# One block for all stages, and second-layer work moved from VectorE to ScalarE and GpSimd

## The diff under test

KeyLatents now gives its instructions as functions that run in the same block as the other three stages, and one set of semaphores counts the weight blocks through all stages (`base`, `used_base`). The banks of its last tiles are placed so that the first slab of the queries can use banks 0 to 3. The first four weight blocks of the queries are loaded once the low parts of x are made, and no longer wait for the last squares; ScalarE rounds blocks 0 to 3 and VectorE makes their low parts inside the last steps of KeyLatents; TensorE multiplies blocks 0, 1 and 2 there. The steps that bring the tokens' factors across (diagonal, spread, pick) stand some blocks later. In the second layer the squares of rows become one ScalarE activation and one VectorE reduction for each of five slabs, where VectorE had eight products with sums, the values weighed by the probabilities are copied out by ScalarE, and GpSimd adds the sink to the sum and raises it to the power -1.

```diff
...
+        self.counted = counted
+        if follows is None:
+            self.loaded = [nc.alloc_semaphore(f"weights_loaded{r}") for r in range(self.raw_depth)]
+            self.hi_made, self.lo_made, self.used = (nc.alloc_semaphore(f"weights_{n}") for n in ("hi_made", "lo_made", "used"))
+            self.loads, self.base, self.used_base = [0] * self.raw_depth, 0, 0
+        else:
+            self.loaded, self.hi_made, self.lo_made, self.used = follows.loaded, follows.hi_made, follows.lo_made, follows.used
+            self.loads = [loads + len(range(r, len(follows.blocks), follows.raw_depth)) if r < follows.raw_depth else loads
+                          for r, loads in enumerate(follows.loads)]
+            self.base = follows.base + len(follows.blocks)
+            self.used_base = follows.used_base + (len(follows.blocks) if follows.counted else 0)
...
-            TURNED, KEYS_TURNED = 6, 4
+            TURNED = 6
+            tile_bank = lambda t: (t + 1) % 3 * 2
+            keys_bank = lambda half: TURNED + 1 - half
...
-                sp.wait_ge(x_squared, NT)
-                queries.load_early(sp)
+                for n in range(queries.ws.early):
+                    if n == TOGETHER * D // (PER_BLOCK * BANK):
+                        sp.wait_ge(x_squared, NT)
+                    queries.ws.start_load(sp, n)
                 sp.wait_ge(consts_loaded, 16 * CONSTS)
...
                 def turn_kr(half, tiles):
+                    pe.wait_ge(c_lo_made, NT - 2 + half)
...
-                    if t == NT - 1:
-                        pe.wait_ge(c_copied, NT - 2)
-                        turn_kr(0, range(NT // 2))
-                turn_kr(1, range(NT // 2, NT - 1))
+                turn_kr(0, range(NT // 2))
+                pe.wait_ge(c_copied, NT - 1)
+                queries.multiply(pe, 0)
+                queries.multiply(pe, 1)
                 turn_c(NT - 1)
-                turn_kr(1, range(NT - 1, NT))
-            @block.scalar
-            def _(act):
+                queries.multiply(pe, 2)
+                turn_kr(1, range(NT // 2, NT))
+            def scalar(act):
...
                 square_x(7)
+                act.wait_ge(bank_full, NT - 1)
+                queries.ws.round(act, 0)
+                queries.ws.round(act, 1)
                 round_c(6)
                 take_c(7)
                 round_kr(0)
+                queries.ws.round(act, 2)
+                queries.ws.round(act, 3)
                 round_c(7)
                 round_kr(1)
...
                 norm_c(6)
+                queries.ws.rest(dve, 0)
+                queries.ws.rest(dve, 1)
                 rest_c(6)
                 mean_c(7)
+                rest_kr(0)
                 norm_c(7)
+                queries.ws.rest(dve, 2)
                 dve.wait_ge(kr_normed, NT)
                 rotate(dve, nc.vector, NT - 1)
-                rest_kr(0)
+                queries.ws.rest(dve, 3)
                 rest_c(7)
                 rest_kr(1)
+            self.sync, self.gpsimd, self.tensor, self.scalar, self.vector = sync, gpsimd, tensor, scalar, vector
+            self.bank_full, self.c_copied, self.c_lo_made, self.kr_lo_made = bank_full, c_copied, c_lo_made, kr_lo_made
...
-            at(0, "diagonal", 0)
-            at(2, "spread", 0)
-            at(4, "pick", 0)
+            at(3, "diagonal", 0)
+            at(4, "spread", 0)
+            at(6, "pick", 0)
...
             def bank(kind, i):
-                return banks[:, 0:SUB, :] if kind == "gate" else banks[:, SUB:, :] if kind == "c" else banks[:, turn_bank(i):turn_bank(i) + 2, :]
+                if kind == "q":
+                    first = 2 * i if i < 2 else turn_bank(i)
+                    return banks[:, first:first + 2, :]
+                return banks[:, SUB:, :] if kind == "gate" and i == 0 else banks[:, 0:SUB, :]
...
             def sync(sp):
+                sp.wait_ge(earlier.bank_full, NT)
...
+            def multiply(pe, n):
+                s, kind, i, k, kt = plan[n]
+                ws.wait_split(pe, n)
+                out = bank(kind, i)
+                if k == 0 and kind == "gate":
+                    if i == 1:
+                        pe.wait_ge(q_copied, 2)
+                    if i == 0:
+                        pe.wait_ge(earlier.kr_lo_made, 2)
+                        pe.wait_ge(earlier.c_lo_made, NT)
+                        pe.wait_ge(rx_step, 5)
+                        pe.wait_ge(rx_step, 7)
+                    else:
+                        pe.wait_ge(gate_added, i)
+                if k == 0 and kind == "q":
+                    if i == 0:
+                        pe.wait_ge(c_split, SUB)
+                        pe.wait_ge(rq_step, 5)
+                    if i == 2:
+                        pe.wait_ge(gate_added, 1)
+                    if i >= 2:
+                        pe.wait_ge(q_copied, i - 1)
+                    turned = last_below(i, i // TRIPLE * TRIPLE)
+                    if turned >= 0:
+                        pe.wait_ge(q_split, 2 * turned + 2)
+                for kk in range(k, k + PER_BLOCK):
+                    if kind == "q":
+                        for t, rows in tiles:
+                            cols = OWN_COLS if t == 0 else HALO_COLS
+                            last = three_passes(nc, out[0:rows, t, 0:SLABW], (cq_hi[:, kk, cols], cq_lo[:, kk, cols]),
+                                                ws.part(n, kk - k, 0, SLABW), kk == 0, kk == kt - 1)
+                    else:
+                        last = feature_slab(nc, ws, n, kk - k, out, x_both, kk, kt)
+                last.then_inc(ws.used, 1)
+                for what, m in beside.get(n, ()):
+                    if what == "spread":
+                        pe.wait_ge(rx_step, 3)
+                        pe.wait_ge(consts_made, MADE)
+                        pe.wait_ge(earlier.c_copied, NT)
+                        nc.tensor.matmul(banks[:, SUB, 0:LIVE], ones[:, :], x_diagonal[:, :], start=True, stop=True)\
+                            .then_inc(rx_step, 1)
+                    elif what == "pick":
+                        pe.wait_ge(rx_step, 5)
+                        totals(r_rows, SUB + 1, ident[:, 0:1]).then_inc(rx_step, 1)
...
             def tensor(pe):
...
+                for n in range(self.BEGUN, len(plan)):
+                    multiply(pe, n)
...
-                for n in range(AHEAD):
-                    ws.round(act, n)
...
-                for n in range(AHEAD):
-                    ws.rest(dve, n)
...
                 def root(m):
                     pool.wait_ge(rows_summed, m + 1)
+                    nc.gpsimd.tensor_scalar(r_rows[:, :], r_rows[:, :], EPS, None, ALU.add).then_inc(rows_raised, 1)
+                    pool.wait_ge(rows_raised, m + 1)
                     nc.gpsimd.tensor_tensor(r_rows[:, :], r_rows[:, :], power[:, :], ALU.pow).then_inc(rows_ready, 1)
...
                 def norm_probs(u):
-                    pool.wait_ge(inverted, u + 1)
+                    b = u % 2
+                    pool.wait_ge(exped, u + 1)
+                    if u >= 2:
+                        pool.wait_ge(p_normed, u - 1)
+                    nc.gpsimd.tensor_tensor(inverse[b][:, :], row_sum[b][:, :], sink_prob[b][:, :], ALU.add).then_inc(inverted, 1)
+                    pool.wait_ge(inverted, 2 * u + 1)
+                    nc.gpsimd.tensor_tensor(inverse[b][:, :], inverse[b][:, :], minus_one[:, :], ALU.pow).then_inc(inverted, 1)
+                    pool.wait_ge(inverted, 2 * u + 2)
                     p = probs[u % 2][:, :, :]
                     nc.gpsimd.tensor_tensor(p, p, along(inverse[u % 2][:, :], P), ALU.mult).then_inc(p_normed, 1)
...
+                def square_rows(m):
+                    act.wait_ge(rows_taken, m + 1)
+                    if m >= 1:
+                        act.wait_ge(rows_summed, m)
+                    source = rows[:, :, 0:SWKV * SWD] if m == 0 else rows[:, (m - 1) % 2, :].rearrange("p (a c) -> p a c", a=2)
+                    nc.scalar.activation(row_squares[:, :, :].rearrange("p (a h) c -> p a (h c)", a=2), source, ACT.Square,
+                                         scale=SWD ** -0.5).then_inc(rows_squared, 1)
+                def take_output(u):
+                    g, j = u // 2, u % 2
+                    act.wait_ge(summed, u + 1)
+                    nc.scalar.activation(o_t[g % 2][:, :, j * CHUNK:(j + 1) * CHUNK],
+                                         banks[:, OUT, 0:PAIRS * CHUNK].rearrange("p (m c) -> p m c", m=PAIRS), ACT.Copy).then_inc(o_taken, 1)
...
+                        elif what == "kv_sum":
+                            square_rows(0)
+                        elif what == "q_sum":
+                            square_rows(m + 1)
+                        elif what == "weigh":
+                            take_output(m)
...
-                    dve.wait_ge(rows_taken, m + 1)
```

(73 more changed lines are left out.)

336 lines of the change are left out of this document (140 added, 196 removed).

## The program it belongs to

```python
def mla_layer(x, norm_g, w_in, ...):
    h = rmsnorm(x, norm_g)
    c_q, c_kv, k_r, gate = jnp.split(h @ w_in, [Q_RANK, Q_RANK + KV_RANK, Q_RANK + KV_RANK + MLA_ROPE], axis=-1)
    q = (rmsnorm(c_q, q_norm_g) @ w_uq).reshape(B, S, MLA_HEADS, MLA_NOPE + MLA_ROPE)
    kv = (rmsnorm(c_kv, kv_norm_g) @ w_ukv).reshape(B, S, MLA_HEADS, MLA_NOPE + MLA_V)
    ...
    k_r = rope(rmsnorm(k_r[:, :, None, :], kr_g), cos, sin)
    ...
    return x + (o.reshape(B, S, MLA_WIDTH) * jax.nn.silu(gate)) @ w_o

def sliding_window_sink_attention(q, k, v, sinks, slopes):
    ...
    s = jnp.where(valid[None, :, None, None, None, :], s + bias, NEG)
    p = jax.nn.softmax(jnp.concatenate([s, sink], axis=-1), axis=-1)[..., :-1]
    return jnp.einsum('bchgqk,bckhd->bcqhgd', p.astype(v.dtype), vb).reshape(B, S, Hq, D)

def swa_layer(x, norm_g, w_in, q_norm_g, sinks, w_o, k_sh, v_sh, slopes):
    h = rmsnorm(x, norm_g)
    q, gate = jnp.split(h @ w_in, [SW_WIDTH], axis=-1)
    q = rmsnorm(q.reshape(B, S, SW_HEADS, SW_HEAD_DIM), q_norm_g)
    o = sliding_window_sink_attention(q, k_sh, v_sh, sinks, slopes)
    return x + (o.reshape(B, S, SW_WIDTH) * jax.nn.silu(gate)) @ w_o
```

## The kernel as it stood

| what | value |
|---|---|
| time, median of 2 runs | 903.07 us (901.36 to 904.78) |
| the profiled execution's own time | 902.72 us |
| its span on the slowest core (core 3) | 900.9 us |
| spans of the eight cores | 891.1 to 900.9 us |
| PE, DVE, ACT, POOL busy over the span | 847.2, 585.6, 542.5, 199.1 us |
| 100 to 140 us: PE, DVE, ACT busy; clock; DMA share | 30.4, 17.2, 20.1 us; 0.84; 0.51 |
| 200 to 580 us: PE, DVE, ACT busy; clock; DMA share | 378.1, 233.9, 230.4 us; 1.00; 0.20 |
| 720 to 760 us | 36.2, 37.1, 29.5 us; 0.96; 0.88 |
| 760 to 800 us | 35.8, 37.4, 29.1 us; 0.96; 0.87 |
| 800 to 840 us | 36.6, 35.7, 29.2 us; 1.00; 0.85 |
| 840 to 880 us | 36.2, 31.7, 25.5 us; 1.00; 0.88 |

### One profiled run, no edit

One profiled execution on the slowest core, in us unless ns is written; L12 is line 12 of the kernel. 1 busy time (PEld: TensorE's weight loads), 2 busy tenths in 40 slices (PEclk: granted clock), 3 DMA queues, 4 the chain that ended last, 5 costly groups with the idle time before them and its releaser, 6 DMA issues. The chain is left out here.

```text
span 900.9 us, 14534 instructions; the slowest of 8 cores (891.1 to 900.9 us)
## 1 busy us (share of the span) xinstructions
PE 847.2 (94%) x5530; PEld 773.1 (86%) x5530; DVE 585.6 (65%) x1116; ACT 542.5 (60%) x1132; POOL 199.1 (22%) x299
## 2 busy tenths in 40 slices
PE   5998959999999999999999999979999998989896
PEld 6998959999999999989999999969899866777674
DVE  4432337779973455656565555567689499989975
ACT  5464546588655665665666555554466567777754
POOL 0112221010114333333333333200113023221100
PEclk9999988999999999999999999989999999999999
DMA  8865468658620001000000004013889598889885
GB/s 230 214 202 153 167 190 248 185 173 237 199 89 25 24 26 45 26 25 25 24 24 24 25 24 140 25 47 108 239 258 321 154 304 276 255 260 312 266 249 199
DMA packets 42629, 135.58 MB, mean 150 GB/s; under 512 B 8000, under 2 KB 8448, under 8 KB 40896
## 3 DMA queue, kind: packets, MB, share of 16 engines
q1 hardware_dynamic: 42560, 134.65, 48.3%
HBM read 133.58 MB, written 1.05 MB: 149 GB/s over the span
## 5 line engine op out<-in xcount | busy, mean ns | idle before, releaser
L153 DVE TENSOR_TENSOR sl_second_w_pairs<-ring,sl_second_w_pairs 128x1024 fp32r<-128x1024 f32 x136 | 167.1, 1245 | 46.3 <-ACT sl_second_w_pairs L139 45.6
L139 ACT ACTIVATE sl_second_w_pairs<-ring 128x1024 fp32r<-128x1024 f32 x136 | 139.8, 1054 | 47.1 <-DMA ring<-in_oa_blocks 19.4
L172 PE MATMUL la_kv<-la_kv_w_hi,c_hi 128*128 128x256 f32 x512 | 149.1, 291 | 0.0
L174 PE MATMUL la_kv<-la_kv_w_hi,c_lo 128*128 128x256 f32 x512 | 144.6, 282 | 0.0
L173 PE MATMUL la_kv<-la_kv_w_lo,c_hi 128*128 128x256 f32 x512 | 144.5, 282 | 0.0
L182 PE MATMUL q_banks<-x_both,q_query_w_hi 128*128 128x384 f32 x320 | 95.5, 369 | 5.6 <-DVE q_query_w_lo L158 5.6
L172 PEld LDWEIGHTS la_kv<-la_kv_w_hi,c_hi 128*128 128x128 f32 x512 | 97.6, 191 | 0.2 <-DVE la_v_lo L1319 0.2
L173 PEld LDWEIGHTS la_kv<-la_kv_w_lo,c_hi 128*128 128x128 f32 x512 | 97.7, 191 | 0.0
L174 PEld LDWEIGHTS la_kv<-la_kv_w_hi,c_lo 128*128 128x128 f32 x512 | 97.5, 190 | 0.0
L183 PE MATMUL q_banks<-x_both,q_query_w_lo 128*128 128x192 f32 x320 | 81.3, 254 | 0.0
L182 PE MATMUL sl_banks<-qn,sl_second_w_pairs 128*128 128x384 f32 x256 | 76.0, 367 | 3.9 <-issue 2.1
(11 more groups left out here) (263 smaller groups left out, 2249.1 us busy)
## 6 DMA issues: line engine op xcount, KB each, us to landing
ring<-in_b_in_blocks SPq DMA_DIRECT2D x64, 512.0 KB, 5.4
ring<-in_gate_blocks SPq DMA_DIRECT2D x32, 512.0 KB, 5.7
ring<-in_oa_blocks SPq DMA_DIRECT2D x32, 512.0 KB, 8.6
ring<-in_ob_blocks SPq DMA_DIRECT2D x32, 512.0 KB, 6.9
ring<-in_x_rows SPq DMA_DIRECT2D x8, 1024.0 KB, 6.4
ring<-in_ukv_blocks SPq DMA_DIRECT2D x16, 512.0 KB, 4.4
ring<-in_q_blocks SPq DMA_DIRECT2D x16, 384.0 KB, 4.2
ring<-in_x_tiles SPq DMA_DIRECT2D x5, 1024.0 KB, 9.8
```

Of the source, the lines that this page charges most:

```text
L139: self.nc.scalar.activation(hi, raw, ACT.Copy).then_inc(self.hi_made, 1)
L153: self.nc.vector.tensor_tensor(lo, raw, hi.bitcast(F32), ALU.subtract).then_inc(self.lo_made, 1)
L172: nc.tensor.matmul(to, a_hi, b_hi, start=clear, stop=False, skip_group_check=True)
L174: return nc.tensor.matmul(to, a_lo, b_hi, start=False, stop=last, skip_group_check=True)
```

## On the chip

Faster: a run takes 0.56% less time than it did.

| | before | after |
|---|---|---|
| time, median of all executions | 901.76 us (12) | 897.54 us (13) |
| ratio to before, with its interval | 1 | 0.9944 (0.9930 to 0.9959) |
| profiled execution, its own time | 902.72 us | 897.80 us |
| spans of the eight cores | 891.1 to 900.9 us | 882.8 to 896.0 us |
| PE, DVE, ACT, POOL busy, slowest core | 847.2, 585.6, 542.5, 199.1 us | 847.8, 579.5, 547.3, 209.1 us |

The change makes the kernel 0.56% faster, 5.0 us (0.0056 x 901.8), with an interval of 3.7 to 6.3 us. The forecast was 14 us. Ratios leave out executions in which one die had a lower clock; the medians of the first line do not, and are rougher.

What follows compares the result with a forecast made beforehand. The prediction took TensorE to bound the kernel nearly everywhere except two stretches: 903 us less 9 us between key latents and queries and 5 us in the second layer gives 889 us, range 882 to 898 us.

Steps and rivals of the forecast that it cites:

- the passage between key latents and queries: From last projection near 123 us to first query matmul at 135.2 us: filling TensorE's holes with weight blocks gains 9 us.
- 5 from the second layer: From 720 to 840 us, VectorE busy 110 of 120 us: less VectorE work makes the kernel 5 us shorter.
- the fourth would begin near 135 instead of 144 us: Queries' fourth weight block, placed at 144 us before, begins near 135 us; this was taken as 9 us gained.
- this gain reaches the second layer whole: TensorE is full from 140 to 580 us, so the 9 us gained before the queries is kept whole.
- the relief itself: VectorE, 720 to 840 us: loses squares, sums with sinks and taken values, gains five reductions; 13 us less, without reciprocals.
- The forty products and their forty accumulator reads: Rows' squares on VectorE in the second layer, counted as 6.2 us with 3.1 us of accumulator reads, all removed.
- the 4.3 us counted for the eight additions: VectorE's adding up of sums and sinks in the second layer, counted as 4.3 us removed.
- a share of 0.92 busy: VectorE busy 110 of 120 us from 720 to 840 us, where TensorE was said not to bound the kernel.
- ScalarE's longer queue: Second layer: ScalarE takes over about 6 us, lengthening its queue before the weights' rounding; a reason to take only 5 us.
- DMA at 0.87: From 720 to 840 us DMA is already busy 0.87 of the time; a reason to take only 5 us.
- The other side: Second layer loses 15 us through ScalarE's added work and GpSimd's three steps per unit, giving 909 us; chance called little.

## Afterwards

### Why the prediction was wrong

**The outcome and its cause.** The kernel became 5.0 us faster (0.9944, 0.9930 to 0.9959), and that comes from the passage between key latents and queries alone. With the joined stages and the old second layer it took 0.9960 (0.9921 to 0.9999) of the time before; with the new second layer and the old passage 1.0015 (0.9968 to 1.0063). In the changed kernel the median core ends the queries 6.0 us earlier (260.7 against 266.7 us) and its span 6.7 us earlier. The forecast was 14 us: 9 from the passage and 5 from the second layer.

**The passage: right in kind, forecast half as large again as it was.** The forecast said that three weight blocks would fit into the holes of the tail, and that the fourth would begin near 135 instead of 144 us. It begins at 131.6 us on the slowest core, earlier than said, and TensorE makes 30 matmuls from 130 to 135 us at full clock. The step that failed is that the gain at the fourth block was taken for the gain of the passage. The fifth block was not asked about: ScalarE first copied the tile q_seen for all heads (2.77 us) and waited for constants before it rounded that block, VectorE's low part came after it, and TensorE stood 4.05 us until 138.2 us, where it had been free at 134.1 us. Behind that hole the clock fell again to 0.50 (139 to 142 us). On the median core the fourth block begins 13.6 us earlier than before (129.1 against 142.6 us), the fifth 9.3 us, the sixth, behind the slow clock, 7.4 us, and the eighth 6.3 us earlier. In the kernel before the same copy ran while TensorE had four split blocks to multiply, the first of them at half speed. From the last matmul of the key latents to the low part of the 16th block the median core took 46.1 us before and 40.9 us after. With the wait for constants moved behind the split of two more blocks and the copy behind six, TensorE's wait for split weights fell from 6.2 to 2.6 us and the queries ended 2.2 us earlier still, with the kernel at 0.9916 (0.9888 to 0.9945) of the time before; the rest went into a new wait of 1.8 us for VectorE. That this gain reaches the second layer whole was right: 6.0 us at 261 us, and 6.7 us at the end.

**The second layer: 5 us forecast, nothing measured.** Two terms failed. The first is the relief itself. The forecast added up 13 us; VectorE's busy time in the 64 blocks of the window attention fell by 5.8 us, from 116.9 to 111.1 us (medians of the eight cores). What was taken away, the reciprocals included, had 11.4 us there that no other instruction overlapped, and the reductions have 2.6 us: a relief of 8.8 us. The forty products and their forty accumulator reads were counted at 6.2 and 3.1 us, but their records overlap: in the trace before, products follow each other every 0.145 us with the reads between them, 5.8 us in all (40 x 0.145). And some 3 us came back, since low parts became slower (64 x 1.227 us before, 64 x 1.281 us after, mean of all cores, 3.5 us). They are slow where they meet GpSimd: the median low part takes 1.22 us in both kernels, but about five of 64 now take 1.6 to 2.07 us, and each of these began during a GpSimd multiplication. An instance in the changed kernel, GpSimd first and then VectorE:

```profile
742.92 1.04 POOL L1636 TENSOR_TENSOR sl_probs<-sl_probs,sl_inverse 128x512 f32<-128x512 f32 x1
743.92 1.18 POOL L1631 TENSOR_TENSOR sl_inverse<-sl_row_sum,sl_sink_prob 128x4 f32<-128x4 f32 x1
745.18 1.33 POOL L1633 TENSOR_TENSOR sl_inverse<-sl_inverse,sl_minus_one 128x4 f32<-128x4 f32 x1
```

```profile
743.14 1.90 DVE L172 TENSOR_TENSOR sl_second_w_pairs<-ring,sl_second_w_pairs 128x1024 fp32r<-128x1024 f32 x1 [1.59 <-ACT sl_second_w_pairs L158]
```

GpSimd's multiplication began first, and VectorE's low part, begun 0.22 us later, ended 1.08 us after the multiplication did: its own length less a little, as if it had stood until then. GpSimd's next operation, on four numbers a partition, then took 1.18 us and ended with VectorE's. Before the change VectorE's reciprocal released GpSimd, VectorE went on at once with a low part, and GpSimd paid: its multiplication took 1.93 us on the mean, and takes 1.18 us now. VectorE's own addition of four numbers paid too, 1.00 us where it began during that multiplication and 0.15 us where it did not, so that part of the 4.3 us counted for the eight additions was this meeting and not work. From the trace before, VectorE and then GpSimd:

```profile
752.59 0.15 DVE L1928 TENSOR_TENSOR sl_inverse<-sl_row_sum,sl_sink_prob 128x4 f32<-128x4 f32 x1
...
753.98 1.00 DVE L1928 TENSOR_TENSOR sl_inverse<-sl_row_sum,sl_sink_prob 128x4 f32<-128x4 f32 x1
```

```profile
753.03 1.93 POOL L1583 TENSOR_TENSOR sl_probs<-sl_probs,sl_inverse 128x512 f32<-128x512 f32 x1 [3.76 <-DVE sl_inverse L1930]
```

The Trainium skill says in "SBUF — State Buffer", section "Who interferes with whom", that a VectorE instruction with two inputs in SBUF contends with a GpSimd instruction that reads SBUF, and puts it as "Issue order, not op shape, decides who blocks". This case's trace agrees, with 1.22 against 2.06 us for the one and 1.18 against 1.93 us for the other.

The second term is that VectorE's relief would shorten the stretch at all. The forecast read a share of 0.92 busy (110 of 120 us) as the limit, and cut 13 to 5 us since TensorE idled for 11 us. The relief became idle time: of 136.4 us VectorE now idles 25.3 us instead of 19.5, and TensorE waits for maxima 7.4 us a core instead of 6.5. These waits come in four places where the scores of two units follow each other with one weight block between. The change touches neither that order nor the maxima. Nor is it simply these waits: when the second scores were put one block later, they went to 0.4 us on the slowest core and came back as waits for split weights (4.8 to 13.4 us), since ScalarE's exponentials then waited 9.7 us for VectorE and held up the rounding; that kernel took 0.9985 (0.9966 to 1.0004) of the time before. Taking 2.1 us off ScalarE left the stretch at 136.3 us, and halving the loads left it at 135.1 us. With the joined stages and the old second layer, where ScalarE has none of the added work and VectorE all of its own, it is 135.8 us. So the other reasons in the forecast, ScalarE's longer queue and DMA at 0.87, do not carry it either: none of these three kernels is more than 1.3 us from the 136.4 us. What remains is the order in which three engines wait for each other at each unit; that this order sets the length is an argument and no run shows it, and an order that would turn VectorE's freed time into a shorter kernel was not found.

That 897.5 us still lies in the stated range of 882 to 898 us, at its edge, is luck: the range was wide enough to hold a second layer that gave nothing.

**The other side.** The forecast's way to a slower kernel, 15 us lost in the second layer by GpSimd's longer chain and ScalarE's added work, did not come: TensorE's waits for the probabilities' low parts were 1.4 us a core before and 1.1 us after, and GpSimd had the room for its 10 us more of busy time (32.1 to 42.6 us in the 64 blocks). ScalarE's busy time there rose by 4.2 us (98.9 to 103.1 us).

### What to carry to other kernels

When work is pulled ahead across a stage's boundary, follow every queue to the first item that was not pulled ahead: a copy nobody needs yet, or a wait for constants, may stand in front of it, and gives part of the gain back. A high busy share of an engine (0.86 for VectorE in the 64 blocks) does not make it the limit; ask of each wait of the bounding engine whether the change moves it, and count only those. Sum a group of short instructions by the distance between their starts and not by their durations, for the records overlap.

### What the runs showed of the hardware

Moving small operations to GpSimd changed which engine is held up, and not only how much work each has: the same VectorE subtraction of 128 x 1024 took 1.19 to 1.46 us before (shortest and longest on the slowest core, from 702 to 838 us) and 1.21 to 2.06 us after, while GpSimd's multiplication of 128 x 512 went from 1.93 to 1.18 us. Two inputs in on-chip memory on both sides are common to all these cases.

Filling most of a hole did not keep the clock. In the changed kernel TensorE stood from 134.1 to 138.2 us, and the granted clock was 0.50 (1.2 GHz) from 139 to 142 us. In the kernel with the copy and the constants moved away it stood (slowest core) 1.1 us at 134.6 us and 1.8 us at 138.2 us, and the clock was still 0.66 on the mean from 140 to 145 us, after 1.00 in the five microseconds before. At half speed a pair of matmuls follows the one before after 0.53 us, against 0.29 us at full speed, so that a block of eight pairs takes 4.3 instead of 2.3 us.
